# Gate rows spread by four products in place of a 1 MB load, decays and substitution placed sooner, output in two stores

### Which function is being tuned?

```python
h = rms_norm(x, norm1_g)
proj = h @ w_in                      # split into cb cc cx | aq ak av | gq gk gv gz | gb ga
# gated DeltaNet, per head, chunks of C = 64 tokens
g = -exp(A_log) * softplus(ga + dt_bias)
gc = cumsum(g)                       # within a chunk: the "gate rows"
diff = gc[..., :, None] - gc[..., None, :]
decay = where(tril, exp(diff), 0)
A = where(strict, (k * beta) @ k.T * decay, 0)
w, u = solve(I + A, ...)             # forward substitution
qk = where(tril, q @ k.T * decay, 0)
...                                  # scan over the chunks, gated per-head RMSNorm
x = x + concat(yc, ya, yg) @ w_out
x = x + relu(rms_norm(x, norm2_g) @ w_up) ** 2 @ w_down
```

### What does the change do?

- The gate sums are put into a padded tile twice (columns 0 and 32 on) and turned by one transpose onto 64 partitions. ScalarE rounds them to the reduced format (gate_parts); VectorE replaces the copy on the lower 32 partitions by the rest, value minus rounded value. The DRAM tensor, its store and the 1 MB load go.
- VectorE widens the parts to 64 x 2048 by a product with a 0/1 mask (pick), so that column (u, t) holds the two parts of row u alone; four products with ones spread and add them onto 128 partitions in PSUM, two units of 8 rows after each other.
- ScalarE and VectorE read these PSUM rows (e_gate, qk_dec, du); three additions or subtractions go from GpSimd to VectorE, in halves.
- Decays, Gram products, the substitution and the turned values are placed one to four chunks sooner.
- The second-to-last chunk closes the sum; x1 is added to it beside the last products, whose halves go to banks of their own and are added and stored one by one.

```diff
-    ROWS_AT, QROWS_AT, EG_AT, BELOW_AT = 53, 59, 61, 62
-    KT_AT, LN_SS_AT, LOG_AT, DEC_AT = [57, 61], 64, 66, 69
-    GRAM_AT, A_AT, VT_AT = [65, 67], [71, 71], [79, 86]
-    ZERO_AT, TT_AT = 70, 71
-    ELIM_AT, ELIM_END = 73, 84
+    ROWS_AT, WIDEN_AT = [55, 57], DU_USED + 2
+    KT_AT, LN_SS_AT, LOG_AT, DEC_AT = [59, 61], 64, 65, 68
+    GRAM_AT, A_AT, VT_AT = [65, 66], [69, 69], [80, 82]
+    ZERO_AT, TT_AT = 69, 69
+    ELIM_AT, ELIM_END = 71, 83
...
+        wide_rows = work_low[:, 4:6].rearrange("p u j n -> p (u j n)")
...
# SyncE
-            sp.wait_ge(out_added, 1)
-            sp.dma_start(out, out_sb).then_inc(out_stored, 16)
+            for i in range(2):
+                part = slice(i * NB // 2, (i + 1) * NB // 2)
+                sp.wait_ge(out_added, i + 1)
+                sp.dma_start(out[:, part], out_sb[:, part]).then_inc(out_stored, 16)
...
# GpSimd
-                if c == QROWS_AT:
-                    pool.wait_ge(gate_spread, 16)
-                    pool.tensor_tensor(qk_dec[:], own_rows, upper_add[:, P - OWN:P].unsqueeze(1).to_broadcast([P, HG, OWN]),
-                                       ALU.add).then_inc(gdn_qrows, 1)
...
-                if c == BELOW_AT:
-                    pool.wait_ge(gdn_eg, 1)
-                    for i in range(2):
-                        pool.tensor_tensor(group(du, i), over(below_add[:], HG), group(du, i),
-                                           ALU.subtract).then_inc(gdn_rows, 1)
...
# ScalarE
-                if c == ROWS_AT:
-                    act.wait_ge(chunk_done, DU_USED)
-                    act.dma_start(flat(du[:]), rows_dram.rearrange("u t -> (u t)").partition_broadcast(P)).then_inc(
-                        gate_spread, 16)
+                if c == A_Q + 5:
+                    act.activation(ones_r[:], ones[0:PARTS], ACT.Copy)
+                    act.wait_ge(gate_turned, 1)
+                    act.activation(gate_parts[:], side[0:PARTS, 2, 0:P], ACT.Copy).then_inc(rows_split, 1)
...
# VectorE
+                if c == WIDEN_AT:
+                    dve.wait_ge(chunk_done, DU_USED)
+                    dve.wait_ge(rows_split, 2)
+                    dve.tensor_tensor(wide_rows[0:PARTS].rearrange("p (u t) -> p u t", u=UNITS),
+                                      gate_parts.bitcast(F32).unsqueeze(1).to_broadcast([PARTS, UNITS, P]),
+                                      pick[:].unsqueeze(2).to_broadcast([PARTS, UNITS, P]), ALU.mult).then_inc(rows_wide, 1)
...
+                    if c == ROWS_AT[i] + 1:
+                        dve.wait_ge(gdn_eg, i + 1)
+                        if i == 0:
+                            dve.wait_ge(chunk_done, DU_USED)
+                        dve.tensor_tensor(qk_dec[:, i * CT:(i + 1) * CT], own_rows(),
+                                          over(upper_add[:, P - OWN:P], CT), ALU.add).then_inc(gdn_qrows, 1)
+                        dve.tensor_tensor(group(du, i), over(below_add[:], HG), tiles(side_ps(0), HG),
+                                          ALU.subtract).then_inc(gdn_rows, 1)
...
-            dve.wait_ge(chunk_done, CHUNKS)
-            dve.tensor_tensor(out_sb, down_bank(), x1[:, 0], ALU.add).then_inc(out_added, 1)
+            dve.wait_ge(chunk_done, CHUNKS - 1)
+            dve.tensor_tensor(x1[:, 0], down_bank(), x1[:, 0], ALU.add).then_inc(x1_summed, 1)
+            dve.wait_ge(x1_summed, 1)
+            for i in range(2):
+                part = slice(i * NB // 2, (i + 1) * NB // 2)
+                if i:
+                    dve.wait_ge(chunk_done, CHUNKS)
+                else:
+                    dve.wait_ge(left_done, 1)
+                dve.tensor_tensor(out_sb[:, part], last_bank(i), x1[:, 0, part], ALU.add).then_inc(out_added, 1)
...
# TensorE
+                    if c == ROWS_AT[i]:
+                        pe.wait_ge(rows_wide, 1)
+                        if i:
+                            pe.wait_ge(gdn_rows, 1)
+                        for n in range(2):
+                            at = (2 * i + n) * NB
+                            ins = pe.matmul(side[:, n], ones_r[0:PARTS], wide_rows[0:PARTS, at:at + NB], start=True, stop=True)
+                        ins.then_inc(gate_spread, 1)
```

More of the change, by code:

```diff
@@ L110, in build @@
     BA = 2 * HG
+    PARTS = 64
     BLOCKS = blocks_of(D, HA, DA, KV, HG, DG)
@@ L184, in build @@
     A_STEPS = 7
-    A_NORM = A_HEADS + KV * A_STEPS + 2
+    A_NORM = A_HEADS + KV * A_STEPS + 3
     Z_AT = ROOT_AT + 2
@@ L241, in build @@
         q_sq = [q_sq_all[:, b * OW:(b + 1) * OW] for b in range(2)]
+        with nc.sbuf_tensor("own_rounded", [P, OW], F32R) as own_rounded:
+            pass
         own_sq = sb("own_sq", [P, OW])
@@ L296, in build @@
         gate = sb("gate", [P, HG, MT])
-        gcum = sb("gcum", [P, HG, MT])
+        gpad = sb("gpad", [P, PARTS])
+        gcum = gpad[:, 0:BA].rearrange("p (h m) -> p h m", m=MT)
+        pick = sb("pick", [PARTS, BA])
+        gate_parts = own_rounded[0:PARTS, 0:P]
+        ones_r = own_rounded[0:PARTS, P:2 * P]
+        wide_rows = work_low[:, 4:6].rearrange("p u j n -> p (u j n)")
         kdecay = sb("kdecay", [P, HG])
         kdiff = sb("kdiff", [P, HG])
[L301 to L304, removed]
+        att_small = sb("att_small", [P, 16])
+        mx, mxs, nmx, esi, es, den, dsum, rden = (att_small[:, 2 * i:2 * i + 2] for i in range(8))
         main = ctx.enter_context(nc.psum_tensor("main", [P, 2, MT, NB], F32))
@@ L314, in build @@
         half_loaded, last_half = sem("half_loaded"), sem("last_half")
+        x1_summed, left_done = sem("x1_summed"), sem("left_done")
         hi_ready, chunk_done = sem("hi_ready"), sem("chunk_done")
@@ L327, in build @@
         gate_dve, gate_act, gate_pe = sem("gate_dve"), sem("gate_act"), sem("gate_pe")
-        gate_turned, gate_copied, gate_stored, gate_spread = (sem(n) for n in (
-            "gate_turned", "gate_copied", "gate_stored", "gate_spread"))
+        gate_spread = sem("gate_spread")
+        gate_turned, rows_split, rows_wide = sem("gate_turned"), sem("rows_split"), sem("rows_wide")
         att_sq, att_sum, att_ln, att_rs, att_qk = (sem(n) for n in (
@@ L409, in down_bank, with last_bank @@
             return main[:, 1, 0]
+        def last_bank(i):
+            return main[:, 1 - i, 1 - i, 0:NB // 2]
         def turned_pair(b):
@@ L429, in spread, with own_rows @@
             return t.unsqueeze(2).to_broadcast([t.shape[0], t.shape[1], n])
-        own_rows = du[:].rearrange("p (h m) t -> p h m t", m=MT)[:, :, 1, P - OWN:P]
+        def own_rows():
+            return side_ps(0).rearrange("p (h m t) -> p h m t", m=MT, t=P)[:, :, 1, P - OWN:P]
         def own_of(t):
@@ L574, in _ @@
                         raw_loaded[u % FLYING], 16)
-            sp.wait_ge(out_added, 1)
-            sp.dma_start(out, out_sb).then_inc(out_stored, 16)
-            sp.wait_ge(out_stored, 16)
-        N_BASE = 14
+            for i in range(2):
+                part = slice(i * NB // 2, (i + 1) * NB // 2)
+                sp.wait_ge(out_added, i + 1)
+                sp.dma_start(out[:, part], out_sb[:, part]).then_inc(out_stored, 16)
+            sp.wait_ge(out_stored, 32)
+        N_BASE = 15
         N_CONST = N_BASE + 2 + 4 + 2 + 4 + 1
@@ L597, in _ @@
             step(pool.memset(eps_col[:], EPS))
+            step(pool.memset(gpad[:], 0.0))
             step(pool.memset(eps_out[:], EPS * EPS * DG))
@@ L610, in _ @@
             for c in range(C_MLP):
-                if c == QROWS_AT:
-                    pool.wait_ge(gate_spread, 16)
-                    pool.wait_ge(gate_dve, 12)
-                    pool.tensor_tensor(qk_dec[:], own_rows, upper_add[:, P - OWN:P].unsqueeze(1).to_broadcast([P, HG, OWN]),
-                                       ALU.add).then_inc(gdn_qrows, 1)
-                    pool.wait_ge(gdn_qrows, 1)
-                    pool.tensor_tensor(qk_dec[:], qk_dec[:], spread(own_of(gcum), OWN), ALU.subtract).then_inc(gdn_qlog, 1)
-                if c == BELOW_AT:
-                    pool.wait_ge(gdn_eg, 1)
-                    for i in range(2):
-                        pool.tensor_tensor(group(du, i), over(below_add[:], HG), group(du, i),
-                                           ALU.subtract).then_inc(gdn_rows, 1)
+                if c == ROWS_AT[1] + 1:
+                    pool.wait_ge(gdn_qrows, 2)
+                    pool.tensor_tensor(qk_dec[:], qk_dec[:], spread(own_of(gcum), OWN), ALU.subtract).then_inc(gdn_qlog, 1)
                 if c == ZERO_AT:
@@ L754, in side_work @@
                 if c == G_DEC:
-                    act.wait_ge(gate_dve, 13)
+                    act.wait_ge(gate_dve, 14)
                     act.activation(kdecay[:], kdiff[:], ACT.Exp).then_inc(gate_act, 1)
[L758 to L763, removed]
-                if c == ROWS_AT:
-                    act.wait_ge(chunk_done, DU_USED)
-                    act.dma_start(flat(du[:]), rows_dram.rearrange("u t -> (u t)").partition_broadcast(P)).then_inc(
```

(47 more changed lines are left out.)

### What did one profiled run look like?

One profiled execution on the slowest core, in us unless ns is written; L12 is line 12 of the kernel. 1 busy time (PEld: TensorE's weight loads), 2 busy tenths in 40 slices (PEclk: granted clock), 3 DMA queues, 4 the chain that ended last, 5 costly groups with the idle time before them and its releaser, 6 DMA issues.

```text
span 529.2 us, 6135 instructions; the slowest of 8 cores (525.5 to 529.2 us)
## 1 busy us (share of the span) xinstructions
PE 457.2 (86%) x2473; PEld 225.0 (43%) x2473; DVE 154.1 (29%) x321; ACT 126.5 (24%) x222; POOL 27.0 (5%) x41
## 2 busy tenths in 40 slices
PE   8999999999999997999999998666766676567667
PEld 7788946787443233655333332221222122122122
DVE  3887744655468995021110000000000000000000
ACT  5874564461414313231010010000000000000000
POOL 2000000000591000000000000000000000000000
PEclk9999999999999997999999999999999999999999
DMA  8999999999999999999999999999999999999994
GB/s 218 336 335 330 337 341 331 340 344 327 336 341 329 345 341 347 338 329 334 344 340 342 339 340 340 339 334 339 339 346 334 342 339 343 329 331 334 341 322 158
DMA packets 27131, 174.56 MB, mean 330 GB/s; under 512 B 3024, under 2 KB 3296, under 8 KB 7648
## 3 DMA queue, kind: packets, MB, share of 16 engines
q1 hardware_dynamic: 26784, 172.60, 96.9%
q10 hardware_dynamic: 320, 1.58, 0.9%
HBM read 173.90 MB, written 0.27 MB: 329 GB/s over the span
## 4 chain that ended last, share of the span: by engine, by line
DMA 55%; PE 31%; DVE 10%; ACT 1%; SPq 1%; issue 1%; POOL 1%; DVEq 0%; ACTq 0%
DMA landing<-in_weights 32%; DMA late_landing<-in_weights 12%; PE main L1319 8%; DMA work_landing<-in_weights 6%; PE main L1312 6%; DMA hi_landing<-in_weights 6%; PE main L1313 6%; PE main L1314 6%; PE side L1539 2%; DVE elim L1200 2%; DVE elim L1196 2%; DVE y L1238 2%; DVE q_all L1147 1%; DVE v_all L1147 1%; POOL du L656 1%
## 5 line engine op out<-in xcount | busy, mean ns | idle before, releaser
L1319 PE MATMUL side<-landing,h_late 128*64 128x512 f32 x264 | 62.9, 600 | 24.2 <-DMA landing<-in_weights 24.2
L1048 DVE TENSOR_TENSOR mix<-q_sq_all 128x256 f32<-128x256 f32 x16 | 6.8, 426 | 246.4 <-ACT q_sq_all L862 246.4
L1312 PE MATMUL main<-w_hi,h_both 128*128 128x512 f32 (+1 forms) x160 | 60.6, 379 | 0.8 <-DVE ring L982 0.6
L1314 PE MATMUL main<-w_hi,h_both 128*128 128x512 f32 (+1 forms) x160 | 59.2, 370 | 0.0
L1319 PE MATMUL main<-landing,mix 128*64 128x512 f32 x212 | 50.9, 601 | 9.1 <-DMA landing<-in_weights 9.0
L869 ACT ACTIVATE tok<-side,rstd 128x512 f32<-128x512 f32 x16 | 11.0, 688 | 183.0 <-PE side L1319 183.0
L1313 PE MATMUL main<-ring,h_both 128*128 128x512 f32 (+1 forms) x144 | 52.9, 367 | 0.0
L1319 PEld LDWEIGHTS side<-landing,h_late 128*64 128x64 f32 x264 | 17.3, 136 | 67.8 <-DMA landing<-in_weights 34.6
L1319 PE MATMUL main<-landing,h_late 128*64 128x512 f32 x184 | 45.6, 616 | 0.0
L963 DVE TENSOR_TENSOR ring<-landing,w_hi 128x1024 fp32r<-128x1024 f32 x25 | 30.2, 1221 | 16.1 <-ACT w_hi L671 16.0
L1312 PEld LDWEIGHTS main<-w_hi,h_both 128*128 128x128 f32 x160 | 30.1, 188 | 8.3 <-issue 3.7
(11 more groups left out here) (281 smaller groups left out, 478.6 us busy)
## 6 DMA issues: line engine op xcount, KB each, us to landing
landing<-in_weights SPq DMA_DIRECT2D x89, 1024.0 KB, 15.5
late_landing<-in_weights SPq DMA_DIRECT2D x24, 1024.0 KB, 15.7
work_landing<-in_weights SPq DMA_DIRECT2D x20, 1024.0 KB, 15.6
hi_landing<-in_weights SPq DMA_DIRECT2D x18, 1024.0 KB, 15.6
landing<-in_weights SPq DMA_DIRECT2D x14, 512.0 KB, 10.0
landing<-in_w_kv SPq DMA_DIRECT2D x4, 544.0 KB, 11.5
landing<-in_weights SPq DMA_DIRECT2D x4, 256.0 KB, 5.4
du<-gate_rows ACTq DMA_DIRECT2D x1, 1024.0 KB, 11.9
```

The source lines that it names most:

```text
L1312: pe.matmul(o, hi, w_h, start=k == 0, stop=False)
L1314: return pe.matmul(o, lo, w_h, start=False, stop=k == KT - 1)
L1319: return pe.matmul(tiles(bank, CT)[rows], left, raw(c)[:, j * CT:(j + 1) * CT], start=first, stop=last)
```

### How fast was the old version?

| what | value |
|---|---|
| time of the profiled execution | 531.29 us |
| its span, slowest core (all cores 525.5 to 529.2) | 529.2 us |
| TensorE busy | 457.2 us (86%) |
| VectorE, ScalarE, GpSimd busy | 154.1, 126.5, 27.0 us |
| moved by DMA | 174.56 MB, mean 330 GB/s |
| main queue's share of the 16 DMA engines' span | 96.9% |
| a VectorE operation over 1024 columns (the low part of a split) | 1221 ns |
| a product of the split weights over 512 columns | 367 to 379 ns |
| VectorE idle before the conv step that starts at 140.14 us | 11.06 us |
| TensorE idle before the first products behind the substitution, at 201.13 us | 3.51 us |
| the last addition, on VectorE, at 526.04 us | 0.69 us |

### What did the forecast say?

The prediction took the DMA engines to bound the kernel from first slices to last. From 535.2 us it took 3.1 for the removed load and 0.5 for the tail, giving 531.6 us, range 529.2 to 534.2.

### Faster or slower?

New time over old: 1.0163, so slower.

The changed kernel took 543.89 us (median of 5 runs, 542.81 to 546.10), the kernel before beside it 535.38 us (median of 5). The ratio is 1.0163, with a 95% interval of 1.013 to 1.0196: slower, by about 8.5 us, where 3.6 us less had been forecast.

What follows compares the result with a forecast made beforehand.

Steps and rivals of the forecast that it cites:

- DMA bounds the kernel, so that bytes count: Whole kernel: DMA share 0.95 to 1.00 at 304 to 336 GB/s, so bytes through the 16 DMA engines and the tail count.
- the longest wait for a slot, 6.0 us, plus the 3.1 us of the removed load leaves over 6 us of transfers in flight: Issuing queue: loads land 15.5 us after issue, so even the longest wait and 3.1 us more leave no idle DMA.
- every later load moves up by 3.1 us if its slots are free: Weight loads after the removed gate-row load: each can move up by 3.1 us, if its slots are free.
- a wait near 200 us that shrinks: TensorE's 3.5 us wait for the substitution shrinks, but DMA share stayed full there, so nothing is gained.
- removing the load gives 3.1 us: The removed 1 MB load of gate rows into du: 1.049 MB at 336 GB/s, 3.1 us saved.
- the new work on VectorE lands where it was idle: Widening of 2048 columns (twice 1.2 us) and GpSimd's former additions land mostly where VectorE stood idle for 11.1 us.
- the tail gives 0.5 us: After the last product, half the width left: about 0.3 us off the addition and 0.2 off the store.
- The strongest way to slower: Products and VectorE's new work delay substitution and slot freeing by over 10 us; transfers run dry, about 538 us.

### Why was the prediction wrong?

The prediction was 3.6 us less; measured were 8.5 us more. The main cause of the loss is one number. The change puts the second transposition of values at chunk 82, two chunks behind the first at 80, where the kernel before had 79 and 86 (so the first of them was placed one chunk later, not sooner). Put back to 86 alone, the changed kernel went from 546.45 to 540.07 us on one chip (the kernel before: 538.44 us), and from 532.1 to 524.7 us in its cores on another chip, where the clock was near full (the kernel before: 526.5 us). A time "in its cores" is here the median span of the cores at a granted clock of 0.96 or more. The chain: the second transposition needs the banks of the first, which VectorE empties with one multiplication; that multiplication stands in VectorE's program behind the substitution steps of the chunks before it. It started at 191.62 us, 7.0 us after the first transposition was done, while TensorE was at the second one two chunks later, at 187.6 us. TensorE waited 5.4 us, no slot came free, no load was issued for 11.0 us, and the DMA engines idled 7.0 us between 190 and 205 us. The Trainium skill (PSUM — Partial Sum Buffer, section Engine vs sequencer instructions) says that VectorE's queue is strictly first in, first out. The trace agrees: the operands were there at 184.6 us, VectorE ran 22 more operations of the substitution, and only then came the multiplication's turn.

This lag stood in the trace of the kernel before: there the multiplication started 7.7 us after the first transposition was done, and ended 0.6 us before the second one began. Nothing waited, but there was no room to place the second one five chunks closer to the first.

Point by point:

- That DMA bounds the kernel, so that bytes count: right as long as the queue is fed. The step that failed is the next one, that the longest wait for a slot, 6.0 us, plus the 3.1 us of the removed load leaves over 6 us of transfers in flight, and no DMA engine idles. It took the kernel before's waits for slots and added the load's time, and put at nothing that the change moves TensorE's own waits. They went from one of 3.5 us to three that sum to 9.3 us (keys 1.4 and 2.5, values 5.4), and the longest wait for a slot from 6.0 to 10.6 us.
- That every later load moves up by 3.1 us if its slots are free: for the most part they were not. Between 140 and 195 us the queue waited 2.6 us for slots before and 35.0 us after, on core 1. The missing megabyte is enough for that: in the kernel before with 64 KB loaded in its place these waits were 30.6 us (8 to 31 over the cores, where the kernel before had 0 to 14). They are not the loss, though. That kernel was 1.1 us faster in its cores than the kernel before, and with the second transposition of values back at 86 the waits were 39.5 us and the loss gone. They mean that the next long wait of TensorE finds fewer transfers in flight.
- The prediction read the new, sooner places only as a wait near 200 us that shrinks. That wait did go, and another, longer one came some ten microseconds sooner. Nor was the substitution sooner: its first step, the transposition into y, began at 164.25 us after 163.07 us before, though its chunk number fell from 71 to 69. A place is only the earliest point; rows, keys and their sums arrived later.
- That removing the load gives 3.1 us: not shown, and not collected here. With the waits for values and keys eased (values at 80 and 86, keys at 60 and 63 in place of 59 and 61), the changed kernel's cores are 3.2 us under those of the kernel before, ratio 0.9945 (0.9927 to 0.9964); forecast were 3.6 us. How those 3.2 us divide between load, tail and sooner places is open, so that the two numbers are close may be luck. Loading 64 KB in place of the megabyte in the kernel before gave only 1.3 us, but while that small load was in flight the transfers moved less than those of the changed kernel (3.9 MB against 4.7 in 15 us), so this is taken for a low estimate.
- That the new work on VectorE lands where it was idle: mostly. The widening took 2.28 us at 125.3 us and delayed nobody. But the subtraction of the second half of the rows came behind conv steps at 141.9 us, and TensorE waited 1.4 us for it; with the keys two chunks apart instead of four it waited 2.5 us more. Moving the keys gave 1.4 us of core span. The four products took 0.39 to 0.49 us each (0.37 forecast).
- That the tail gives 0.5 us: about 0.3. From the last product's end to the end of the span it was 3.2 us before and 2.9 us after, on core 1; the store of half the size landed in 1.8 us after 2.1, and an extra addition of 0.69 us stands in the tail now.
- The strongest way to slower that the prediction gave named the right mechanism (slots freed late, transfers run dry) and put 538 us on it and a chance of 0.01 on over 2%; the loss, 1.6%, stayed under 2%. It asked for a delay of over 10 us from the products and VectorE's new work; 5.4 us from the values' place, behind waits of 3.9 us, were enough.

That the same gap costs more without slack was seen on the kernel before. With its values at 80 and 82 TensorE waited 7.0 us in place of 3.5, and no load was issued for 11.9 us. But the DMA engines idled only 1.6 us between 190 and 210 us (a share of 0.92), and the cores lost 1.6 us (527.9 after 526.3), not six. The Trainium skill (Perfetto Trace Analysis, section Optimization Strategy) says that the same gap repeating on the engine that should be saturated can mean that there is no space for the next tile. Here the DMA engines show one gap, not a repeating one, and the space was missing because TensorE had not yet used what it held, not because there was less of it.

Also open: how the loss beyond the values' wait divides between the missing load's slack and the keys' waits. The kernel before with both the small load and its values at 80 and 82, which would set the two apart, was not run.

### What carries over to other kernels?

A share of 1.00 does not say how far the stream is from running dry; the waits of its issuing queue say more. Where the queue waits for its own transfers, there is slack: 3.5 us more of waiting cost 1.6 us here. Where it waits for a consumer to free a slot, the kernel can still be as fast as before (39.5 us of such waits, and 527.1 us after 527.6 in the cores), but a long stall of the consumer is paid in full: with the values put back and 4.3 us less of waiting by TensorE (5.0 us in sum after 9.3) the cores were 6.5 and 7.4 us faster. Before moving work to other places in a program of fixed order, look at both sides of each shared bank: how many operations stand on the reading engine's queue between the two uses, and how long those take.

### What did the runs show of the hardware that was not expected?

- A load of 64 KB, one row of 512 B spread over 128 partitions, took 11.6 us from issue to landing beside the weights on core 1 (9.1 to 12.6 over the eight cores), as long as the 1 MB version (11.9 us; 11.0 to 11.9). In that time the DMA engines read 1.01 busy at 301 GB/s and then 0.78 at 182 GB/s. The changed kernel, without such a load, read 0.98 at 269 GB/s in one stretch of 5 us. A busy share near one is not a rate.
- Chips differ in their granted clock core by core: on one, cores 6 and 7 stood near 0.94 with every kernel and took 8 us longer (535.5 against 527.6 us for the kernel before); on two others the same kernel's cores were near 0.99 in most runs. On those two cores TensorE's clock is already 0.88 to 0.89 in the first 100 us. With the freeing of slots, which TensorE paces, the loads come later there: in the 64 KB run core 6's DMA share between 100 and 150 us was 0.81, core 1's 0.98.
- After the wait of 5.4 us the granted clock read 0.78 between 190 and 195 us and 0.88 in the next 5 us, at the very time when TensorE had to catch up. The second transposition took 1.94 us where the first took 1.09, and the next four products 1.74 us where 1.08 is usual: 1.5 us on top of the 5.4. With the wait of 7.0 us (the kernel before, values at 80 and 82, core 2) it read 0.50, the lower level of 1.2 GHz, from 185 to 195 us.
